# A two-layer encoder in fp32: order of the first loads and casts, and the number format of one gated embedding

### Which function is being tuned?

```python
for i in range(DEPTH):          # 2 layers, x is (512, 1024), D_FF 2816
    h = h + 0.5 * swiglu(rmsnorm(h, g[i, 0]), w_ffn_in[i, 0], w_ffn_out[i, 0])
    hn = rmsnorm(h, g[i, 1])
    h = h + (diff_attention if i % 2 == 0 else neighbourhood_attention)(hn, ...)
    h = h + 0.5 * swiglu(rmsnorm(h, g[i, 2]), w_ffn_in[i, 1], w_ffn_out[i, 1])
    gate = sigmoid(rmsnorm(h, g[i, 3]) @ w_ple_gate[i] + b_ple_gate[i])
    h = h + gate * (p[i] @ w_ple_proj[i])        # p[i] is (512, 256)
```

### What does the change do?

The loads of the first four chunks are strung out behind those of x; the first four chunks get their low parts from VectorE; TensorE takes the first two chunks by parts; 14 small matmuls are run before all. In layer 0's gated embedding, x, p and the weights are used as they are, in plain fp32, and its ten chunks are put three to a place. The casts of the next block come at three gate tiles behind.

```diff
-            _stage(("proj", _l), [DT] * 2, _raw)
-            _stage(("gate", _l), [DT] * DT, _raw)
+            _stage(("proj", _l), [DT] * 2, True)
+            _stage(("gate", _l), [DT] * DT, True)
-BY_DVE = set(range(FIRST["in", 1], FIRST["kqv", 1]))
+BY_DVE = set(range(RING)) | set(range(FIRST["in", 1], FIRST["kqv", 1]))
+N_GATE, N_IN2 = FIRST["proj", 0], FIRST["in", 2]
+def _turn(n):
+    if n < N_GATE:
+        return n - N_WIN
+    if n < N_IN2:
+        return N_GATE - N_WIN + (n - N_GATE) // 3
+    return N_GATE - N_WIN + GATE_TRIPLES + n - N_IN2
...
         def norm_act_high(act, nu, m):
-            act.activation(x_parts(nu, m)[0], src, ACT.Identity, scale=gain).then_inc(xh_ready, 1)
+            dst = x_f[:, m, 0:W] if nu == 3 else x_parts(nu, m)[0]
+            act.activation(dst, src, ACT.Identity, scale=gain).then_inc(xh_ready, 1)
         def norm_dve(dve, nu, m):
-            norm_dve_low(dve, nu, m)
+            if nu != 3:
+                norm_dve_low(dve, nu, m)
             norm_dve_add(dve, nu, m)
...
+        def warm_pe(pe):
+            pe.wait_ge(warm_set, 1)
+            for _ in range(WARM):                      # WARM = 14
+                pe.matmul(ps[:, B_WARM, 0:P], inv_rms[:, 0:P], inv_rms[:, 0:P], start=True,
+                          stop=True)
+        def first_two_pe(pe):
+            n0, nu, banks = FIRST["in", 0], 0, (B_G, B_U)
+            def high(u, k0, k1):
+                pe.wait_ge(hi_ready, HI_COUNT[n0 + u])
+                for k in range(k0, k1):
+                    x_wait(pe, nu, k)
+                    block_high(pe, banks[u], n0 + u, k, x_of(nu, k), k == 0)
+            def lows(u, k0, k1):
+                weights_wait(pe, n0 + u)
+                for k in range(k0, k1):
+                    mm = block_low(pe, banks[u], n0 + u, k, x_of(nu, k), k == DT - 1)
+                return mm
+            high(0, 0, 4)
+            lows(0, 0, 4)
+            high(0, 4, 6)
+            high(1, 0, 6)
+            lows(0, 4, 6)
+            lows(1, 0, 6)
+            for u in range(2):
+                high(u, 6, DT)
+                lows(u, 6, DT).then_inc(chunk_done, 1)
         # in ffn_in_pe, first block, third chunk
+                elif f == 0 and u == 2:
+                    weights_wait(pe, n0 + u)
+                    products(u, 0, DT // 2)
+                    norm_pe(pe, nu)
+                    mm = products(u, DT // 2, DT)
...
+        def gate_block(pe, bank, n, b, x, first, last):
+            return pe.matmul(ps[:, bank, 0:W], raw_of(n)[:, b * P:(b + 1) * P], x, start=first,
+                             stop=last)
         def gate_pe(pe):
-                    mm = block(pe, WIN, m % 4, n0 + m, k, x_of(nu, k), k == 0, k == DT - 1)
+                    mm = gate_block(pe, m % 4, n0 + m, k, x_f[:, k, 0:W], k == 0, k == DT - 1)
         def gate_act(act):
             for m in range(DT + 2):
-                if m < DT:
-                    split_hi(act, ahead_of(n0 + m))
+                if m > 2:
+                    split_hi(act, N_IN2 + m - 3)
         def gate_dve(dve):
             for m in range(DT + 2):
                 if m < DT:
-                        side_add(dve, ("gate", 0, m), ps[:, m % 4, 0:W], z)
-                    dve.tensor_tensor(z, z, inv_of(WIN), ALU.mult).then_inc(z_ready, 1)
+                    dve.wait_ge(chunk_done, n0 + m + 1)
+                    dve.tensor_tensor(z, ps[:, m % 4, 0:W], inv_of(WIN), ALU.mult
+                                      ).then_inc(z_ready, 1)
...
-                split_lo(dve, n0 + m + LO_AHEAD_GATE)
+                if m > 2:
+                    split_lo(dve, N_IN2 + m - 3)
...
         # ScalarE, start
+            for m in range(DT):
+                act.wait_ge(x_in[m // 2], 16)
+                norm_act_high(act, 0, m)
+                if m == 0:
+                    split_hi(act, 0)
+                if m == 5:
+                    split_hi(act, 1)
+            for m in range(DT):
+                norm_act_square(act, 0, m)
+                if m == 1:
+                    split_hi(act, 2)
+            split_hi(act, 3)
         # SyncE, start
-            for n in range(RING):
-                stream(n)
+            stream(0)
+            sp.wait_ge(x_in[0], 16)
+            stream(1)
+            sp.wait_ge(x_in[DT // 2 - 1], 16)
+            stream(2)
+            stream(3)
         # VectorE, start
+            dve.memset(inv_rms[:, 0:P], 0.0).then_inc(warm_set, 1)
             for m in range(DT):
                 dve.wait_ge(x_in[m // 2], 16)
                 norm_dve_low(dve, 0, m)
-                if m % 2 == 1:
-                    norm_dve_add(dve, 0, m // 2)
+                if m == 1:
+                    split_lo(dve, 0)
+                if m == 5:
+                    split_lo(dve, 1)
-            for m in range(DT // 2, DT):
+            for m in range(DT):
                 norm_dve_add(dve, 0, m)
+                if m == 0:
+                    split_lo(dve, 2)
+            split_lo(dve, 3)
```

More of the change, by code:

```diff
@@ L134, with later @@
 WO_PLACES = [((N_WO + _m) % RING, 0) for _m in range(RING)] + [(5, 1), (5, 2), (6, 0), (6, 1)]
+N_GATE, N_IN2 = FIRST["proj", 0], FIRST["in", 2]
+GATE_TRIPLES = -(-(N_IN2 - N_GATE) // 3)
+def _turn(n):
[4 more added lines that the diff above has]
+    return N_GATE - N_WIN + GATE_TRIPLES + n - N_IN2
+def later(n, turns):
+    return max(k for k in range(n, N_ATTN + 1) if _turn(k) <= _turn(n) + turns)
 def _triple(n):
@@ L141, in _triple @@
     if n < N_ATTN:
-        return WIN_ORDER[(n - N_WIN) % RING_WIN]
-    return WIN_ORDER[(N_ATTN - N_WIN + (n - N_ATTN) % RING) % RING_WIN]
+        return WIN_ORDER[_turn(n) % RING_WIN]
+    return WIN_ORDER[(_turn(N_ATTN) + (n - N_ATTN) % RING) % RING_WIN]
 _held = [_triple(N_ATTN + r) for r in range(RING)]
@@ L156, in place_of @@
         return WO_PLACES[n - N_WO]
+    if N_GATE <= n < N_IN2:
+        return _triple(n), (n - N_GATE) % 3
     return _triple(n), 0
@@ L183 @@
     SIDES += [("in", _f, u) for u in range(2 * FT)] + [("out", _f, m) for m in range(DT)]
-    if _f == 1:
-        SIDES += [("proj", 0, m) for m in range(DT)] + [("gate", 0, m) for m in range(DT)]
 for _t in range(DT):
@@ L310, in trunk @@
         xw = place("xw", (P, DT, XB), F32R, c)
+        x_f = place("x_f", (P, DT, XB), F32, [c[0] - DT * XB * 4])
         spare_at = [c[0]]
@@ L322, in trunk @@
         p_raw = place("p_raw", (P, PT, W), F32, c)
-        pw = place("pw", (P, PT, W2), F32R, c)
+        c[0] += PT * W2 * 4
         assert own_at[0] <= c[0]
@@ L356, in trunk @@
         eps_set = sem("eps_set")
+        warm_set = sem("warm_set")
         gains_scaled = sem("gains_scaled")
@@ L389, in trunk @@
         act_lo_ready = sem("act_lo_ready")
-        p_hi_ready = sem("p_hi_ready")
-        p_lo_ready = sem("p_lo_ready")
+        ple_ready = sem("ple_ready")
         proj_done = sem("proj_done")
@@ L491, in ahead_of @@
                 return n + LO_AHEAD
-            return min(n + RING_WIN - 1, N_ATTN + RING - 1 if n < N_ATTN else N_SPLIT)
+            if n >= N_ATTN:
+                return min(n + RING_WIN - 1, N_SPLIT)
+            if n < N_WIN or later(n, RING_WIN - 1) >= N_ATTN:
+                return min(n + RING_WIN - 1, N_ATTN + RING - 1)
+            return later(n, RING_WIN - 1)
         def weights_wait(pe, n):
@@ L559, in x_wait @@
         def x_wait(pe, nu, k):
-            pe.wait_ge(xl_ready, nu * DT + k + 1)
+            if nu == 3:
+                pe.wait_ge(xh_ready, nu * DT + k + 1)
+            else:
+                pe.wait_ge(xl_ready, (nu - (nu > 3)) * DT + k + 1)
         def norm_act_high(act, nu, m):
@@ L650, in trunk @@
         IN_EARLY = [(), (0, 2, 1), (0, 2, 1)]
+        WARM, B_WARM = 14, 7
         def ffn_buffers(f):
@@ L676, in ffn_in_pe @@
             if f == 0:
-                pe.wait_ge(hi_ready, 1)
-                for k in range(DT):
+                first_two_pe(pe)
+            elif IN_EARLY[f]:
+                for k in range(DT - 1):
                     x_wait(pe, nu, k)
[L680 to L696, removed]
+                    for u in IN_EARLY[f]:
+                        if k == 0:
+                            weights_wait(pe, n0 + u)
+                            bank = (B_G, B_U)[u % 2] + u // 2
+                            if f == 2:
+                                pe.wait_ge(z_ready, 4 + bank + 1)
+                            elif bank in WO_BANK:
+                                pe.wait_ge(h_new, H0["wo", 0] + WO_BANK.index(bank) + 1)
+                        products(u, k, k + 1)
             x_wait(pe, nu, DT - 1)
[L698 to L701, removed]
+            for u in range(2 if f == 0 else 0, 2 * FT):
+                if u in IN_EARLY[f]:
                     mm = products(u, DT - 1, DT)
+                elif f == 0 and u == 2:
[3 more added lines that the diff above has]
+                    mm = products(u, DT // 2, DT)
                 else:
@@ L709, in ffn_in_pe @@
```

(44 more changed lines are left out.)

### What did one profiled run look like?

How to read it: one execution, slowest core, us unless ns; L and a number is a source line. 1 busy time by engine, 2 the same in 40 slices (tenths; PEclk the granted TensorE clock), 3 DMA queues, 4 the chain that set the end, 5 groups by cost and what they waited for, 6 DMA issues and landing times.

```text
span 1131.5 us, 15102 instructions; the slowest of 8 cores (1121.0 to 1131.5 us)
## 1 busy us (share of the span) xinstructions
PE 1057.8 (93%) x5705; PEld 875.0 (77%) x5705; DVE 581.4 (51%) x1122; ACT 525.3 (46%) x974; POOL 285.4 (25%) x135
## 2 busy tenths in 40 slices
PE   2999999999999999988999999987999989779998
PEld 1788888888888888666899999986999988675332
DVE  4522222222211124887658996778998666682001
ACT  4422222222232244667557765677766545453101
POOL 2444444443444554223000000000000017550000
PEclk9999999999999999999999999998999989888887
DMA  7323222222233432233339765765775859948995
GB/s 217 94 94 93 93 93 93 94 77 77 76 93 103 135 115 85 85 103 103 117 120 317 259 215 179 234 208 168 253 246 155 254 171 305 324 135 283 338 325 213
DMA packets 58615, 190.64 MB, mean 168 GB/s; under 512 B 6960, under 2 KB 7856, under 8 KB 58544
## 3 DMA queue, kind: packets, MB, share of 16 engines
q1 hardware_dynamic: 56032, 184.41, 51.6%
q10 hardware_dynamic: 2512, 5.28, 1.6%
HBM read 189.40 MB, written 0.26 MB: 168 GB/s over the span
## 4 chain that ended last, share of the span: by engine, by line
PE 74%; DVE 12%; ACT 5%; DMA 4%; issue 3%; POOL 1%; ACTq 0%; DVEq 0%; SPq 0%
PE ps L506 16%; PE ps L514 11%; PE ps L518 11%; PE ps L513 11%; PE ps L1696 8%; PE ps L507 7%; DMA w_raw<-in_w 3%; DVE w_lo L474 2%; PE ps L1086 2%; PE ps L1088 2%; PE ps L1087 2%; DVE q_b L1526 2%; DMA h<-in_x 1%; PE ps L975 1%; POOL w_lo L474 1%
## 5 line engine op out<-in xcount | busy, mean ns | idle before, releaser
L474 POOL TENSOR_TENSOR w_lo<-w_raw,w_hi 128x1024 fp32r<-128x1024 f32 (+2 forms) x124 | 280.4, 2272 | 402.6 <-ACT w_hi L469 402.3
L469 ACT CAST w_hi<-w_raw 128x1024 fp32r<-128x1024 f32 (+2 forms) x286 | 269.5, 957 | 212.1 <-PE ps L518 186.4
L513 PE MATMUL ps<-x_hi,w_hi 128*128 128x512 f32 x416 | 167.9, 404 | 20.1 <-DVE x_lo L599 20.1
L474 DVE TENSOR_TENSOR w_lo<-w_raw,w_hi 128x1024 fp32r<-128x1024 f32 (+2 forms) x162 | 174.6, 1099 | 6.8 <-ACT w_hi L469 6.6
L506 PE MATMUL ps<-xw,w_hi 128*128 128x368 f32 x544 | 166.0, 378 | 5.1 <-DVE w_lo L474 3.7
L514 PE MATMUL ps<-x_lo,w_hi 128*128 128x512 f32 x416 | 167.6, 403 | 0.0
L518 PE MATMUL ps<-x_hi,w_lo 128*128 128x512 f32 x416 | 162.9, 395 | 0.0
L507 PE MATMUL ps<-xw,w_lo 128*128 128x184 f32 x544 | 138.5, 255 | 0.0
L506 PEld LDWEIGHTS ps<-xw,w_hi 128*128 128x128 f32 x544 | 108.4, 199 | 6.2 <-DVE w_lo L474 4.2
L513 PEld LDWEIGHTS ps<-x_hi,w_hi 128*128 128x128 f32 x416 | 78.9, 190 | 43.4 <-ACT w_hi L469 13.8
L507 PEld LDWEIGHTS ps<-xw,w_lo 128*128 128x128 f32 x544 | 110.1, 202 | 0.2
(11 more groups left out here) (217 smaller groups left out, 1656.7 us busy)
## 6 DMA issues: line engine op xcount, KB each, us to landing
w_raw<-in_w SPq DMA_DIRECT2D x261, 512.0 KB, 5.4
w_raw<-in_w SPq DMA_DIRECT2D x48, 384.0 KB, 3.8
w_raw<-in_w SPq DMA_DIRECT2D x48, 320.0 KB, 3.5
w_spare<-in_w SPq DMA_DIRECT2D x21, 512.0 KB, 12.1
bias_a<-in_bias_a ACTq DMA_DIRECT2D x16, 192.0 KB, 4.8
h<-in_x ACTq DMA_DIRECT2D x4, 512.0 KB, 14.5
bias_b<-in_bias_b SPq DMA_DIRECT2D x1, 736.0 KB, 6.7
gate_row<-in_gate_row SPq DMA_DIRECT2D x2, 128.0 KB, 7.0
```

The costliest lines, as they stand in the source:

```text
L469: act.copy(w_buf[i][1][:, 0:size], w_buf[i][0][:, 0:size]).then_inc(hi_ready, 1)
L474: eng.tensor_tensor(w_buf[i][2][:, 0:size], w_buf[i][0][:, 0:size], w_buf[i][1][:, 0:size].bitcast(F32), ALU.subtract).then_inc(done, 1)
L513: pe.matmul(ps[:, bank, :], hi, x[0], start=first, stop=False)
```

### How fast was the old version?

| | |
|---|---|
| time, median of 3 | 1130.41 us (1130.37 the lowest) |
| the profiled execution | 1133.26 us, span 1131.5 us |
| TensorE matmul busy | 1057.8 us, 93% of the span |
| VectorE, ScalarE, GpSimd busy | 581.4, 525.3, 285.4 us |
| spans of the cores | 1121.0 to 1131.5 us |

### Did it help?

Change in run time: -0.96%.

The changed kernel takes 1119.9 us (median of 5 runs) against 1130.41 us; the ratio is 0.9904, 95% interval 0.9887 to 0.9922. It is 10.5 us faster where 21 us were forecast, and lies just above the range of 1100 to 1118 us. One run in five of either kernel fell into a slower state of the chip (1230.41 and 1233.11 us); the ratio leaves it out.

The account below looks back on a forecast made before the run. The prediction took TensorE to bound both changed stretches while waiting for inputs, so shorter waits would reach the end time. Start and gate summed to 1130 - 12 - 9 = 1109 us, range 1100 to 1118.

Parts of the forecast that it names:

- Gate gives 9 us: Layer 0's gated embedding: the next block's fifth tile can start near 777.5 instead of 786.1 us, about 9 us less.
- The forecast's end of gate, 764.5 us: Gated embedding: taking 2.56 us a gate tile, gate was forecast to end near 764.5 us.
- the waits for low parts, 3.21 and 5.47 us, go: Gated embedding: TensorE's waits for low parts, 3.21 and 5.47 us, were forecast to disappear.
- VectorE's 3.0 us a tile: Gated embedding: VectorE needs about 3.0 us a tile with one subtraction, so the next block's last input comes near 772.5.
- Fp32 costs 3.3 us on 80 blocks: Gated embedding: plain fp32 at 0.160 us a record, two a block, against 0.279 us for the split pair; 3.3 us more.
- The reduced clock in gate goes: Gated embedding: some of the reduced clock, 0.86 over 32.4 us, was forecast to go.
- The start gives 12 us: Kernel start: shorter input waits let the third chunk count as begun near 24 instead of 36.5 us, about 12 us less.
- where the third chunk begins: Kernel start: TensorE's third weight chunk was forecast to count as begun near 24 us, against near 36.5 before.
- cast and subtracted by 21 us: Kernel start: the third weight chunk lands near 19 us and is cast and subtracted by 21.
- 2 us for the sum of squares: Kernel start: the sum of squares, now interrupting the third chunk, costs perhaps 2 us more.
- The way to slower: Start and gate: VectorE's added work delays the sum of squares, lowers TensorE's clock, stalls gate; about 1136 us; slower: 0.02.

### Why was the prediction wrong?

**The main cause: ScalarE, in program order, waited for a chunk of the next block ahead of work that TensorE needed.** A limit (`ahead_of`) says how many chunks ahead ScalarE casts. The change counts it in turns of the weight places (a place is a set of three buffers, and a turn is one use of one), where the old kernel counted chunks; these lines of the change decide it:

```diff
         def ahead_of(n):
             ...
-            return min(n + RING_WIN - 1, N_ATTN + RING - 1 if n < N_ATTN else N_SPLIT)
+            ...
+            return later(n, RING_WIN - 1)      # the last chunk that is at most 7 turns on
```

The ten raw chunks of the gated embedding (two for the projection of p, eight for gate) now take four turns, three to a place, instead of ten. From the last chunk of the feed-forward, seven turns ahead therefore reach past them: four turns of gate and three chunks of the next block; less the two that are taken off, its first chunk. So ScalarE met that chunk's cast before the copy of the feed-forward's last output tile. The chunk is loaded after the ten raw ones; ScalarE stood 15.31 us, and TensorE, its four banks full, 11.57 us. With that one cast kept back, and nothing else changed, the kernel took 1104.09 instead of 1119.9 us (0.9784 against 0.9904 of the kernel before), no product of gate waited, and gate began 14.1 us sooner (732.45 against 746.52 us). In time it is worth 13.6 us, more than the 10.9 us by which the forecast of 1109 us was missed. The Trainium skill's page "TensorE: Matmul & The Clock Gate", section "Architectural detail: the array is 16× 32×32, not 1× 128×128", says that ScalarE's and VectorE's queues are strictly first in, first out; this trace agrees, with the copy, ready since TensorE ended the tile near 727.5 us, at 739.63 us right behind the cast at 738.68 us.

**Gate gives 9 us: wrong, by the step that gate begins without a pause behind the feed-forward.** The forecast's end of gate, 764.5 us, less eight tiles of 2.56 us, is a begin at 744.0 us. That fits the old begin at 746.58 us, without its wait of 3.21 us and with the projection of p 0.7 us longer. It put ScalarE's part at nothing, without asking where ScalarE stands at that moment or what it is next to do. On the start's 9.6 us sooner the begin would be about 734.4 us; measured were 746.52 us, and 732.45 us with the one cast kept back. The forecast did say that the waits for low parts, 3.21 and 5.47 us, go, and they went. But a wait of 11.57 us took their place, and on the old start the new gate alone measured 1128.1 against 1129.29 us. The mechanism behind the 9 us was sound and even too small: with the cast kept back, the stretch from the output projection to the next block's last product took 299.5 us (850.4 - 550.9, means over the cores) against 313.6 us before, 14.1 us less. One term that was too large is VectorE's 3.0 us a tile: with the cast kept back its scaled tiles begin at 745.56, 748.17, 750.79 and 753.41 us, without idle time, 2.62 us apart. So the 1104.09 us of that run lie in the forecast's range by two errors of opposite sign: 2.4 us less from the start and 5 us more from gate than forecast.

**Fp32 costs 3.3 us on 80 blocks: right.** 112 records took 17.62 us, or 0.157 us each, 0.315 us a block, against 0.320 us forecast. The Trainium skill's page "FP8 and Floating Point Precision", section "TensorE Precision Notes", gives true fp32 four passes through the array. No run here counts passes; by that figure an estimate for 184 columns at 2.4 GHz is 4 x 184 / 2.4 = 307 ns, near what the trace has; it takes one column a cycle, which the fp32r products here come near (512 columns in 0.233 us, against 512 / 2.4 = 213 ns).

**The reduced clock in gate goes: wrong as the kernel stands.** It was 0.86 over 32.4 us before; after, it fell to 0.50 in the pause, and the second half of the projection took 4.91 instead of 2.68 us. With the cast kept back it was 1.00 in every window from 720 to 765 us.

**The start gives 12 us: right in kind, 9.6 us in size.** The start put alone into the kernel before measured 1121.09 us, 8.1 us less, and was 10.2 us ahead at the output projection. The mis-sized step is where the third chunk begins: 24 us were forecast, 26.60 us measured. The forecast took it from the arrival of its weights, cast and subtracted by 21 us, plus 2 us for the sum of squares, and did not ask when TensorE is through with the first two chunks. The weights were ready at 21.35 us (a subtraction of 1.23 us that began at 20.12), as said. But TensorE was still at the first two chunks until 26.60 us: it began them at 10.59 us and did the first 16 products 0.43 us apart or with short waits, up to 19.09 us, at a granted clock of 0.50. The sum of squares cost no wait. An estimate from the same timeline: at 0.233 us each, and behind the low parts of x (the four from 13.01 us on come 0.68 us apart), these 16 would end near 16.8 us and the third chunk begin near 24.3 us, so the pace accounts for some 2.3 of the 2.6 us. No run had it, for the slow pace went on when the small matmuls were nearly doubled and the pause after them cut from 4.01 to 1.41 us, so what it would take to avoid it is open.

**The way to slower** that was named, VectorE's added work in the start and in gate, did not come: no product waited for VectorE in the start beyond 0.58 us, and in gate VectorE kept up (TensorE did 112 products in 17.62 us without a wait).

### What carries over to other kernels?

When work is taken away from an engine and the order of what remains is set by a distance ("cast this many chunks ahead"), list the engine's new order at the seams of the stages: an item that waits for a late load holds everything behind it, however ready. A change of the unit in which the distance is counted (here three chunks to a turn) moves that seam without a line being changed there. And when loads come sooner, ask whether the consumer itself can finish its backlog by then.

### What was not expected of the hardware?

Small matmuls at the head did not keep TensorE's clock up. With 26 of them and a pause of only 1.41 us behind them, the granted clock fell from 0.99 to 0.50 (1.2 GHz) near 12 us, after 2 us in which the engine had been busy for 0.80; it rose again between 18 and 19 us, after the engine had been busy without a pause since 13.71 us.

The clock's record can mislead at the start of a run. In the kernel before, products came 0.43 us apart by 14.86 us, the pace that the changed kernel has at 0.50, and yet the window there shows 1.00:

```profile
14.43 0.63 PE L514 MATMUL ps<-x_lo,w_hi 128*128 128x512 f32 x1
14.86 0.63 PE L513 MATMUL ps<-x_hi,w_hi 128*128 128x512 f32 x1
```

```profile
12.00:15.00 3.00, 1.16 (x3) 0.97 (x4) 1.90 (x3) 1.82 (x4) 1.14 (x1) 1.00 0.98 307
```

And the ten raw chunks, 5 MB in a row at some 318 GB/s with the DMA engines 0.99 busy, held nobody who did not ask for the eleventh: with the cast kept back, TensorE was busy for all of the 15 us from 720 to 735 us.
